# Moving two modulation blocks out of the attention's turns, and ScalarE's copies ahead of the recurrence's exponent

**Profiler page.** How to read it: one execution, slowest core, us unless ns; L and a number is a source line. 1 busy time by engine, 2 the same in 40 slices (tenths; PEclk the granted TensorE clock), 3 DMA queues, 4 the chain that set the end, 5 groups by cost and what they waited for, 6 DMA issues and landing times.

```text
span 1263.9 us, 18845 instructions
## 1 busy us (share of the span) xinstructions
PE 1232.0 (97%) x8106; PEld 929.4 (74%) x8106; DVE 592.6 (47%) x961; ACT 485.5 (38%) x743; POOL 81.7 (6%) x87
## 2 busy tenths in 40 slices
PE   8999989999999999999999999999999999989998
PEld 6887888999998989989999999734434344443433
DVE  3677756454556577485665656522122221212011
ACT  4543555434445644565664554511111111111112
POOL 2121000000000221011111000000000000000000
PEclk9999999999998999999999999999999999999999
DMA  9887345655543635354356559999999999999996
GB/s 352 286 299 249 141 134 202 231 184 184 181 137 133 209 133 167 128 193 152 132 192 211 177 167 369 396 394 421 421 421 421 421 421 420 421 421 421 421 421 271
DMA packets 103411, 349.43 MB, mean 276 GB/s; under 512 B 6338, under 2 KB 9840, under 8 KB 79264
## 3 DMA queue, kind: packets, MB, share of 16 engines
q1 hardware_dynamic: 101488, 345.56, 71.9%
q0 software_dynamic: 1664, 2.60, 0.7%
q10 hardware_dynamic: 176, 0.07, 0.0%
HBM read 347.15 MB, written 1.05 MB: 275 GB/s over the span
## 4 chain that ended last, share of the span: by engine, by line
PE 81%; DMA 7%; DVE 5%; ACT 3%; SPq 2%; issue 1%; DVEq 0%; ACTq 0%
PE bank L556 45%; PE bank L988 14%; PE bank L1028 7%; DMA weights<-in_expert_w_gate 4%; PE bank L771 2%; DMA weights<-in_expert_w_up 2%; PE bank L586 2%; PE bank L475 2%; DVE WHL L1495 1%; PE bank L511 1%; SPq L2407 1%; ACT WHL L1048 1%; PE bank L826 1%; SPq L2405 1%; PE bank L828 1%
## 5 line engine op out<-in xcount | busy, mean ns | idle before, releaser
L556 PE MATMUL bank<-XH,WHL 128*128 128x256 f32 x2912 | 538.0, 285 | 4.9 <-DVE XL L1515 2.7
L556 PEld LDWEIGHTS bank<-XH,WHL 128*128 128x128 f32 x2912 | 459.6, 193 | 10.1 <-issue 6.6
L556 PE MATMUL bank<-XL,WHL 128*128 128x256 f32 x1456 | 413.0, 284 | 0.0
L1495 DVE TENSOR_TENSOR WHL<-weights,WHL 128x1024 fp32r<-128x1024 f32 x221 | 277.4, 1275 | 195.0 <-ACT WHL L1048 194.6
L1048 ACT ACTIVATE WHL<-weights 128x1024 fp32r<-128x1024 f32 x221 | 228.9, 1054 | 182.5 <-PE bank L556 174.7
L556 PEld LDWEIGHTS bank<-XL,WHL 128*128 128x128 f32 x1456 | 281.0, 193 | 0.1
L988 PE MATMUL bank<-arena 128*64 128x512 f32 x476 | 141.0, 595 | 2.0 <-DMA arena<-in_expert_w_gate 2.0
L556 PE MATMUL bank<-WHL,XH 128*128 128x512 f32 x320 | 101.2, 392 | 0.0
L988 PEld LDWEIGHTS bank<-arena 128*64 128x64 f32 x476 | 42.8, 137 | 69.8 <-issue 63.2
L2225 DVE SCALAR_TENSOR_TENSOR y_lo<-bank,small,y_hi 128x512 fp32r<-128x512 f32 x30 | 22.5, 751 | 119.9 <-ACT y_hi L1469 119.1
L1028 PE MATMUL bank<-arena,masks 128*64 128x512 f32 x264 | 75.6, 596 | 0.7 <-ACT masks L1456 0.7
(11 more groups left out here) (373 smaller groups left out, 1342.6 us busy)
## 6 DMA issues: line engine op xcount, KB each, us to landing
weights<-in_w_in SPq DMA_DIRECT2D x58, 1024.0 KB, 5.1
arena<-in_expert_w_gate SPq DMA_DIRECT2D x31, 1024.0 KB, 26.0
arena<-in_expert_w_down SPq DMA_DIRECT2D x31, 1024.0 KB, 26.3
arena<-in_expert_w_up SPq DMA_DIRECT2D x28, 1024.0 KB, 25.3
weights<-in_w_ada SPq DMA_DIRECT2D x22, 1024.0 KB, 8.2
weights<-in_expert_w_down SPq DMA_DIRECT2D x16, 1024.0 KB, 26.4
weights<-in_expert_w_gate SPq DMA_DIRECT2D x15, 1024.0 KB, 26.3
weights<-in_expert_w_up SPq DMA_DIRECT2D x14, 1024.0 KB, 26.6
```

The costliest lines, as they stand in the source:

```text
L556: ins = e.matmul(o, l, r, start=first, skip_group_check=True, stop=g.part == g.parts - 1 and k == g.kc - 1 and n == 2)
L1495: e.tensor_tensor(lo, unit_weights(g, u), hi, ALU.subtract).then_inc(S.w_lo, 1)
```

**Starting point.**

| what | value |
|---|---|
| median of the timed runs | 1265.2 us |
| the profiled execution, its span | 1265.53 us, 1263.9 us |
| PE (TensorE) busy | 1232.0 us (97%) |
| DVE (VectorE) busy | 592.6 us (47%) |
| ACT (ScalarE) busy | 485.5 us (38%) |
| DMA, mean over the span | 276 GB/s |

**Task.**

```python
mod = jax.nn.silu(c) @ w_ada[l] + b_ada[l]            # 6 x 1024 columns: 12 blocks of 512
sh1, sc1, g1, sh2, sc2, g2 = jnp.split(mod[:, None, :], N_MOD, axis=-1)
u = rmsnorm(h, norm1_w[l]) * (1.0 + sc1) + sh1
proj = u @ w_in[l]
hq, hf, hi, hg, aq, ak, av = jnp.split(proj, offs, axis=-1)
o_hg = hgrn2(hq, hf, hi, hg, lower_bounds[l], hgrn_gnorm_w[l])   # gated recurrence, ends in a norm by head
o_da = diff_attention(aq, ak, av, lam, lambda_init, diff_subln_w[l])   # two softmaxes a head, ends in a norm
mix = jnp.concatenate([o_hg, o_da], axis=-1) @ w_out[l]
h = h + g1 * mix
u = rmsnorm(h, norm2_w[l]) * (1.0 + sc2) + sh2        # then the feed-forward and the second block (mixers, experts)
```

**Patch.** Modulation blocks 8 and 9 leave the turns 4 and 5. Block 8 is summed at the end of turn 9 and turned in turn 10; block 9 is summed between `wo0` and `wo1` and turned in the middle of `wo1`. Their loads move behind those of `hv` and `hg`, they swap banks, and the fold's sums stand in the bank, which is released after the second VectorE instruction instead of the first. The two spins of the attention (18 and 16 products) are left out. ScalarE's copies of turned attention weights and outputs of the steps 0 to 3 come ahead of the recurrence's exponent in a turn.

```diff
@@ -138,7 +138,6 @@
         small = sb("small", [P, 96])
         spare = sb("spare", [P, 3 * T])
         c32 = spare[:, 0:T].rearrange("p (k q) -> p k q", k=KC)
-        fold = sb("fold", [P, 8])
         rstd, r1 = spare[:, T:2 * T], spare[:, 2 * T:3 * T]
         epsc = sb("epsc", [P, 1])
         eps2 = sb("eps2", [P, 1])
@@ -358,7 +357,7 @@
 
         ADA = [0, 2, 1] + list(range(3, 12))
         order = (["ada0", "ada2", "hf0", "hq0", "ada1", "ada3", "hf1", "hq1", "aq", "ada4", "ada5", "ak", "ada6", "ada7", "av",
-                  "ada8", "ada9", "hv", "hg", "wo0", "wo1", "ada10", "ada11", "fg0", "fu0", "fg1"]
+                  "hv", "hg", "ada8", "wo0", "ada9", "wo1", "ada10", "ada11", "fg0", "fu0", "fg1"]
                  + [g.name for g in G[G.index(by["fu1"]):G.index(by["gq"])]] + ["gd"] + [g.name for g in G[G.index(by["gq"]):]])
         slot_of, nload = {}, 0
         s_slot = [sem(f"slot{i}_loaded") for i in range(RING)]
@@ -413,6 +412,7 @@
         S.consts, S.rows_T, S.pcol, S.cT = sem("consts"), sem("rows_T"), sem("pcol"), sem("cT")
         S.xT, S.hT_v = sem("xT"), sem("hT")
         S.ada_s, S.ada_a, S.ada_t, S.mod = (sem(n) for n in ("ada_sums", "ada_rows", "ada_turned", "ada_mod"))
+        ada_bank = lambda i: 6 + (i + (i in (8, 9))) % 2
         modulated = lambda n: (S.mod, 2 * n)
         S.x_a, S.x_v, S.x_p = (sem("start_by_" + n) for n in ("act", "dve", "pe"))
         X_SQUARES, X_RMS, X_RSTD, X_BOUNDS, X_LAMBDA, X_FIRST_HI, X_FIRST_LO = 2, 3, 4, 5, 6, 7, 4
@@ -501,7 +501,7 @@
 
             def ada_sum(i, rs=range(2)):
 
-                b = 6 + i % 2
+                b = ada_bank(i)
                 if 0 in rs:
                     clear(b)
                     w.wait_ge(S.cT, 1)
@@ -515,12 +515,12 @@
 
             def ada_turn(i):
 
-                b = 6 + i % 2
+                b = ada_bank(i)
                 w.wait_ge(S.ada_a, i + 1)
                 for c in range(4):
                     ins = e.transpose(bank[b][:, c * P:(c + 1) * P], mrow[i % 2][:, c * P:(c + 1) * P], ident[:, :])
                 ins.then_inc(S.ada_t, 1)
-                free[b] = (S.mod, 2 * i + 1)
+                free[b] = (S.mod, 2 * i + 2)
 
             def ada(step, ns):
                 for n in ns:
@@ -634,8 +634,6 @@
                             ins = e.transpose(bank[6][:, c * P:(c + 1) * P], dW[h % 2][:, c * P:(c + 1) * P], ident[:, :])
                         ins.then_inc(S.da_t, 1)
                         free[6] = (S.da_c, h + 1)
-                        if step == 1:
-                            spin(by["hv"].banks[0], 16)
                     if 2 <= step < HEADS + 2:
                         h = step - 2
                         clear(7)
@@ -651,8 +649,6 @@
                         h = step
                         w.wait_ge(*by["aq"].freed[1])
                         w.wait_ge(*by["ak"].freed[1])
-                        if step == 0:
-                            spin(by["hv"].banks[0], 18)
                         for m in range(2):
                             clear(6 + m)
                             for j, (a0, a1) in enumerate(SPAN):
@@ -881,10 +877,15 @@
             run(gemm("hf1"))
             run(gemm("hq1"))
             weave([gemm(n) for n in ("aq", "ak", "av", "hv", "hg", "wo0")],
-                  (0, ada(ada_sum, range(4, 10))),
+                  (0, ada(ada_sum, range(4, 8))),
                   (-1, gated(HG, [(S.hb, 1), by["hq1"].freed[1]], by["hv"].freed[1])),
-                  (0, ada(ada_turn, range(4, 10))), (4, diff()), (9, gated_spread(HG, S.hg_n)))
-            run(gemm("wo1"))
+                  (0, ada(ada_turn, range(4, 8))), (10, ada(ada_turn, [8])), (4, diff()),
+                  (9, gated_spread(HG, S.hg_n)), (9, ada(ada_sum, [8])))
+            ada_sum(9)
+            wo1 = gemm("wo1")
+            next(wo1)
+            ada_turn(9)
+            run(wo1)
             norm_sums(0)
             ada_sum(10)
             ada_sum(11)
@@ -1134,7 +1135,7 @@
 
             def ada_row(i):
                 w.wait_ge(S.ada_s, i + 1)
-                e.activation(mrow[i % 2], bank[6 + i % 2][:, :], ACT.Copy).then_inc(S.ada_a, 1)
+                e.activation(mrow[i % 2], bank[ada_bank(i)][:, :], ACT.Copy).then_inc(S.ada_a, 1)
 
             def ada(ns):
                 for n in ns:
@@ -1168,8 +1169,8 @@
                              scale=1.0 / L.dv).then_inc(L.rms, 1)
                 yield
 
-            def diff():
-                for step in range(HEADS + 3):
+            def diff_copies(steps):
+                for step in steps:
                     if 1 <= step <= HEADS:
                         h = step - 1
                         w.wait_ge(S.da_t, h + 1)
@@ -1182,6 +1183,10 @@
                         e.activation(mixT[:, 4 + h, :], bank[7][:, 0:T], ACT.Copy).then_inc(S.da_o, 1)
                         w.wait_ge(S.da_o, h + 1)
                         e.activation(aq[:, h, :], mixT[:, 4 + h, :], ACT.Square).then_inc(S.da_q, 1)
+                    yield
+
+            def diff_exps():
+                for step in range(HEADS + 3):
                     if step < HEADS:
                         h = step
                         w.wait_ge(S.da_m, 5 * (h + 1))
@@ -1337,9 +1342,11 @@
             weave([gemm("aq", to_features(aq, scale=0.125)), gemm("ak", to_features(ak)), gemm("av", to_tokens(av)),
                    gemm("hv", to_tokens(hv)), gemm("hg", to_features(hg, func=ACT.Silu, after=[(S.hb, 1)])),
                    out_of_hgrn()],
-                  (0, ada(range(4, 10))), (-1, gated(HG)), (4, diff()))
+                  (0, ada(range(4, 8))), (10, ada([8])), (4, diff_copies(range(HEADS))), (-1, gated(HG)),
+                  (4 + HEADS, diff_copies(range(HEADS, HEADS + 2))), (4, diff_exps()))
             for k in range(4, KC):
                 split_x(8 + k, k, mixT[:, k, :], (S.da_d, DA_NORMED[k - 4]))
+            ada_row(9)
             run(gemm("wo1"))
             norm_rms(0, lambda k: (S.res, k + 1))
             norm_split(0, 16, 24)
@@ -1535,11 +1542,12 @@
             def modulation(i):
                 n = ADA[i]
                 w.wait_ge(S.ada_t, i + 1)
-                e.tensor_reduce(fold[:, 4 * (i % 2):4 * (i % 2) + 4].unsqueeze(2),
-                                bank[6 + i % 2][:, ::32].rearrange("p (c q) -> p c q", c=4), AXX, ALU.add).then_inc(S.mod, 1)
+                b = ada_bank(i)
+                e.tensor_reduce(bank[b][:, 4:8].unsqueeze(2), bank[b][:, ::32].rearrange("p (c q) -> p c q", c=4), AXX,
+                                ALU.add).then_inc(S.mod, 1)
                 w.wait_ge(S.mod, 2 * i + 1)
-                e.tensor_tensor(modc[:, 4 * n:4 * n + 4], fold[:, 4 * (i % 2):4 * (i % 2) + 4], pcol[:, 4 * n:4 * n + 4],
-                                ALU.add).then_inc(S.mod, 1)
+                e.tensor_tensor(modc[:, 4 * n:4 * n + 4], bank[b][:, 4:8], pcol[:, 4 * n:4 * n + 4], ALU.add).then_inc(
+                    S.mod, 1)
 
             def ada(ns):
                 for n in ns:
@@ -1965,14 +1973,17 @@
                                  ALU.mult, ALU.add).then_inc(S.hb, 1)
             run(hq1)
             weave([gemm("aq"), gemm("ak"), gemm("av"), gemm("hv"), gemm("hg"), out_of_hgrn()],
-                  (-1, gated(HG, [(S.hb, 1), by["hq1"].freed[1]])), (0, ada(range(4, 10))), (4, diff()))
+                  (-1, gated(HG, [(S.hb, 1), by["hq1"].freed[1]])), (0, ada(range(4, 8))), (10, ada([8])), (4, diff()))
+            for k in range(4, KC):
+                split_x(8 + k, k, mixT[:, k, :])
+            wo1 = gemm("wo1", residual(16, 0))
+            next(wo1)
+            modulation(9)
             w.wait_ge(*modulated(10))
             e.scalar_tensor_tensor(out=scl[:, 8:16], in0=modc[:, 32:40], scalar=1.0,
                                    in1=pcol[:, ROWS["norm2"]:ROWS["norm2"] + 8], op0=ALU.add,
                                    op1=ALU.mult).then_inc(S.scl, 1)
-            for k in range(4, KC):
-                split_x(8 + k, k, mixT[:, k, :])
-            run(gemm("wo1", residual(16, 0)))
+            run(wo1)
             norm_rstd(0)
             norm_apply(0, 16, 8, 24)
```

**Estimate beforehand.** TensorE was taken to bound the turns until VectorE's fixed order takes over. 5.5 us gained, 2.3 and 5 lost, about 1 given back: 0.8 us slower, 1266.0 us, between 1261.3 and 1269.5 in 8 of 10 cases.

**Outcome.** Change in run time: +0.61%.

The changed kernel takes 1272.3 us, the median of 5 runs (1271.44 to 1273.77), beside 1265.2 us before: a ratio of 1.0061, with a 95% interval of 1.0051 to 1.0072. It is 7.1 us slower. Its profiled execution took 1273.7 us with a span of 1271.9 us, 8.0 us longer than the one of before.

The account below looks back on a forecast made before the run.

Parts of the forecast that it names:

- The turns: Attention turns: about 12 us leave TensorE's order, but VectorE's fixed softmax order limits the gain to 5.5 us.
- The other outcome that it named, 1260.5 us: Whole kernel: VectorE keeps up and the late gate load costs only 2 us; being over 0.2% faster had chance 0.25.
- The late gate load: Before the feed-forward: first gate load queues behind three held-up loads, some 8 us later; residual about 5 us late.
- The clock: Behind the turns: a filled wait may keep TensorE faster, giving back up to 1.7 us, about 1 in the sum.
- The moved work: Behind the turns: block 8's fold and block 9's sums, placed later, cost some 2.3 us together.
- block 8's fold: At the attention's norm: the fold holds the norm's bank for about 1.3 us.

**Why the prediction was wrong.**

It forecast 1266.0 us, between 1261.3 and 1269.5, most likely no difference; measured were 1272.3 us, 7.1 us more than before.

**The main cause.** Block 9's sums now stand behind the first half of the output projection, and its weights keep two slots of the ring of five until then. Two of the four loads of the blocks 10 and 11 wait for these slots and a third stands behind them in the queue, so the three leave together at 184.94 us. The first load of the feed-forward, the gate weights, is issued behind them at 187.78 us. That is no later than before (189.50 us), but now it shares the DMA engines with them and lands after 10.44 us, where before, alone, its weights were in use after 5.28. ScalarE and VectorE, which split those weights ahead of the residual in their fixed order, wait for it, and with them the second norm. In the profiled execution the projection ended at 197.01 us and the residual began at 201.61; TensorE, idle for 5.7 us, then did the norm's sums at a granted clock of 0.50 in 5.8 instead of 3.7 us. With nothing altered but two spare slots for block 9's weights the kernel took 1264.19 us, 8.1 us less than the changed one, and its feed-forward started 5.0 us ahead of the kernel before. What was left, 3.0 us, is TensorE's branch at the very end, 3.41 to 3.50 us in every run without the 34 identity products and 0.37 in every run with as many as before, wherever they stood. With both repaired the kernel took 1260.7 us: the change with these two repairs is worth about 5 us (1265.71 less 1260.7). The spare slots were not tried in the kernel before.

**The turns: right.** The prediction had 12 us leave TensorE's order and only 5.5 us gained, since VectorE's fixed order bounds the turns. In five runs without the spins at their old places the projection behind the last head's scores came 5.7 or 5.8 us earlier, in the changed kernel's own profiled execution 3.3, with the granted clock at 0.50 behind a wait of 3.5 us. VectorE's chain from the first softmax to the second head's weights was 20.4 us, where "some 20" was said. The other outcome that it named, 1260.5 us, is not added up there: with 2 us for the late load its other terms would ask for 8.0 us from the turns.

**The late gate load: right in mechanism, near in size.** Three more loads ahead of it, and the residual about 5 us beyond the projection's end, were said. Three loads it was, and the residual began 4.6 us behind the projection in the changed kernel, and 5.0 to 6.1 us behind it in three other kernels that left this load as late. The working is looser than its result: it had the load some 8 us later with 0.92 us to spare, which would make 7 us; measured from the projection's end the load came 5.6 us later. With TensorE's wait there filled with identity products the residual began just when it did before the change: the lead of the turns had gone into this load.

**The clock: the step that was looked at from one side.** The prediction let a filled wait give TensorE's clock back, up to 1.7 us. That came: the first half of the output projection behind block 8's sums took 5.94 us instead of 7.49, so the term put at about 1 us was 1.55. But a wait that the change opens can take the clock away too, and the prediction had itself forecast such a wait ahead of the norm, without that price. It is 2.1 us in the norm's sums (5.8 beside 3.7), shown by filling the wait with identity products: the sums then took 3.7 us, though the load was as late. In two other kernels with the late load the sums took 5.2 and 5.5 us.

**The branch: the step that was missing.** Nothing in the sum stood for it. The 3.1 us fall behind the last output, where no engine is busy; the trace of the kernel before has the branch at 0.37 us, and it gave no hint that the count of instructions ahead of it matters. The Trainium skill (Runtime: NRT & Kernel Launch, Instruction fetch mechanics) says that a taken branch whose target lies outside the instructions held at that moment waits for a fetch by DMA. The traces agree in so far as the page of the profile counts 20 packets in an instruction queue wherever the branch was long and 19 wherever it was short, over eight kernels; that the packet is this fetch is not shown.

**The moved work: right in sum.** It was put at 2.3 us, less about 1 us of clock given back. With the spare slots, which take the late load out, the lead shrinks from 5.7 us at the turns to 4.9 at the residual; with 1.55 us of clock given back in between, the work itself cost about 2.35. That the sum agrees is partly luck: block 8's fold was put at 1.3 us in the way of the attention's norm, and its two instructions took 0.18 and 0.16 us.

So the terms that were listed came near: 5.7 gained, 0.8 lost to the moved work with the clock it gave back, and about 5 to the load, which is nothing either way. What failed are a price that the sum left out, the 2.1 us of the norm's clock, and a term that it did not have, the 3.1 us of the branch: 5.2 of the 7.1 us measured, and they carry it out of the range. The other 1.9 us stay open. The profiled execution lost 2.4 us of clock in the turns, and two of the other kernels lost about 6 us to the late load instead of 5; how much of either is in the median is not shown.

**What to carry to other kernels.**

When work that uses a ring of buffers is moved later, follow the buffer and not only the work: whatever is next in the queue waits for its release, and a load behind it, for another stage, may be the one that comes late because it now shares the DMA engines with what was held up. Moving that load ahead is no cure where the ring is full, since another takes its place; a slot outside the ring was. And when instructions leave a program, look at the branches behind its last output too, and at the clock behind each new wait.

**What the runs showed of the hardware.**

- A taken branch at the end took TensorE 0.37 us in five kernels and 3.41 to 3.50 us in three; the other engines took 0.045 to 0.067 us in all of them. The long ones are those with 34 spin products fewer. At how many products the time changes was not tried.
- The granted clock stood at 1.00 or 0.50 in these stretches, and a wait in the same turns brought it down in one execution and not in another: in the turns 0.50 lay at 131.9 to 138.7 us in the changed kernel and cost 2.4 us, while three runs with the same turns came to the same point 2.4 us earlier. In one of them, with the spare slots, the granted clock was 1.00 there and 0.50 from 119.6 to 123.0 us, at no cost that shows.
- In three places a short VectorE instruction with two operands from SBUF that met a running instruction of GpSimd ended with it. The fold's second instruction, 4 columns wide, first from the kernel before and then from the changed one, where one operand comes from PSUM (ns, min/median/max):

```profile
L1541 DVE TENSOR_TENSOR modc<-fold,pcol x12: 161/594/1055, 21.6 to 250.2; 128x4 f32<-128x4 f32 x12
```

```profile
L1549 DVE TENSOR_TENSOR modc<-bank,pcol x12: 161/162/164, 22.1 to 254.8; 128x4 f32<-128x4 f32 x12
```

Before, the one at 103.86 us (1.05 us) ended at 104.91, with GpSimd's product of 103.09 us (1.79 us), which ended at 104.88; the next two, at 113.31 and 129.27 us (1.02 us each), ended 0.02 and 0.01 us behind GpSimd's products in the same way. The wait does not seem to have gone away: in the changed kernel it fell to the next instruction with two operands from SBUF, a split that took 1.98 us,

```profile
104.28 0.16 DVE L1549 TENSOR_TENSOR modc<-bank,pcol 128x4 f32<-128x4 f32 x1
104.42 1.98 DVE L1502 TENSOR_TENSOR WHL<-weights,WHL 128x1024 fp32r<-128x1024 f32 x1
```

where the same split right behind the old fold took 1.21 us. That GpSimd is the reason is read from the ends that coincide; it was not tried by itself.
